# Two mixers of a decoder trunk on one core: modulation units by a quota per task, and six small moves beside them

## The chip, the cores and the metric

One core of one Trainium2 chip. The metric is the device time of one execution, in microseconds (us). The engines are called PE (TensorE), DVE (VectorE), ACT (ScalarE), POOL (GpSimd) and SP (SyncE, which here only issues DMAs).

## What is computed

Two layers on 256 tokens of width 1024, all in fp32. Each layer normalises x, scales and shifts it by a conditioning vector (the modulation), runs three kinds of attention side by side, lifts and gates them, projects them and adds the result to x. Then comes a channel mixer: a dense SwiGLU of width 2816 in layer 0, in layer 1 eight experts of width 3584, of which each token takes two. The modulation of a layer is six vectors, `c @ w_mod`:

```python
def rms_norm(x, g):
    xf = x.astype(jnp.float32)
    y = xf * lax.rsqrt(jnp.mean(xf * xf, axis=-1, keepdims=True) + EPS)
    return (y * g.astype(jnp.float32)).astype(x.dtype)
```

## The kernel before

The kernel keeps x in SBUF and streams all weights once. SP loads them in a fixed order, one unit of 512 KB after the other, into a ring of six slots (`raw`). For accuracy each fp32 weight unit is split: ACT writes the high part `w_hi` (L954), DVE the low part `w_lo` (L1813), and PE multiplies in three passes (L1203, L1204, L1205: high by high, low by high, high by low). A unit may be split up to three slots ahead of the one that PE consumes.

A layer is: norm, **mixer**, norm, channel mixer. The mixer is a list of operations written out by `mixer_ops`. Every engine walks the same list and does its share of each entry. Around twenty attention tasks, t0 to t19, this list holds products that have nothing to do with the task (units of `qk`, `v`, `gate`, `lift`), which fill PE while the softmax of the task runs elsewhere. A task goes: PE makes the scores (L1400, L1407), DVE adds the bias rows and finds the maximum (L1886), ACT takes the exponential (L1009), DVE makes the sums' reciprocals and scales (L1893 to L1923), PE turns the probabilities (L1420), ACT (L1017) and DVE (L1908) copy them as `prob_t`, PE makes the values (L1445), PE turns the output (L1454), ACT and DVE split it (L1021, `ot_lo` L1938). ACT copies the v columns out of PSUM as `vals` (L983). Tasks 2, 4, 6 and 8 end with `norm_out`, whose inverse root DVE takes by three Newton steps (L1763 to L1767).

Into that list a second one is woven: **modulation units**. Each is one 512 KB unit of `w_mod` that neither ACT nor PE touches: DVE multiplies it by the conditioning vector and adds it to `mod` (L1823). There are 48 of them in mixer 0 (for parts (0,1), (0,2) and (1,0)) and 32 in mixer 1. When the 16 units of a part are done, a **sum** for each of its rows follows (`mod_sum`): PE sums over the partitions into PSUM bank 7 (`sum_part`, L1466), and ACT (`copy_part`, L872) or DVE (`scale_part`, L1830) reads it out. Everything small goes through bank 7 (turned outputs, forget gates, sums), and each user waits until the one before was read (`misc_read`). Where the units stand was set by weights: nothing before t3, then 3 parts behind each unit of v, gate and lift, 2 behind scores and values, none behind qk.

**POOL** loads the bias rows of tasks 8 and up as three DMAs of 768 KB (L840) and one of 128 KB (L843), each behind a wait for the scores of a task. `small_parameters` (ACT L957, DVE L1838) splits the forget gate's weights and makes lambda; both engines do it at the first scores.

**Norms.** `norm_factors` (L1747) calls `newton` on the two sums of a token pair of tiles (128x2), then scales a diagonal (`diag`, L1758), which PE multiplies x by. Each of the nine Newton instructions ends in a wait for itself (`step`). It is called at norm 0 to 3 and at the end, and at `norm_out`.

**Dense block.** ACT runs it as a hardware loop (L1066) over 10 pairs of blocks of the 22. Each pass splits weights (L1050), and applies Silu (L1058). The functions of ACT come in tables, loaded by ACT_TABLE_LOAD.

Of the kernel before, what the change touches and what calls it, by code (L numbers as in the profile page):

```python
# [26 lines left out]
ALU = mybir.AluOpType  # L27
ACT = mybir.ActivationFunctionType
# [4 lines left out]
NT = S // P  # L33
# [59 lines left out]
        self.src, self.shape, self.mod, self.beside = src, shape, mod, beside  # L93


def mixer_ops(l, w):


# [61 lines left out]
    ops = qk(0) + va  # L160
# [24 lines left out]
    woven, done = [], 0  # L185
    if l + 1 == DEPTH:
        woven.append(("gain", None, dict(src="norm_ffn_g", l=l)))
    last = max(i for i, o in enumerate(ops) if o[0] == "turn_merged") - 8

    begin = next(i for i, o in enumerate(ops) if o[0] == "scores" and o[2]["t"] == 3)  # L190
    spare = [(i > begin) * {"qk": 0, "v": 3, "gate": 3, "lift": 3, "scores": 2, "values": 2}.get(o[0], 0) for i, o in enumerate(ops[:last])]
    for i, o in enumerate(ops):
        woven.append(o)
        if i < last:
            upto = len(todo) * sum(spare[:i + 1]) // sum(spare)
            woven += todo[done:upto]
            done = upto
    assert done == len(todo)
    if l + 1 == DEPTH:
        woven.append(("gain", None, dict(src="final_norm_g", l=0)))  # L200
# [156 lines left out]
def trunk(nc, x_in, c, norm_mix_g, norm_ffn_g, w_mod, b_mod, w_in, b_forget, lam_q1, lam_k1, lam_q2, lam_k2,  # L357
# [24 lines left out]
    with ExitStack() as ctx:  # L382
# [415 lines left out]
        def _(pool):  # L798
# [35 lines left out]

            pool.wait_ge(bias_rows, 16)
            for gr in range(G + 1):
                pool.wait_ge(scores_done, 4 + gr)
                r = 2 * A_HEADS + gr
                if gr < G:
                    pool.dma_start(bias[:, r:2 * A_HEADS + G * B_HEADS:G, :], toeplitz(2 * A_HEADS + gr * B_HEADS, B_HEADS))\  # L840
                        .then_inc(bias_late, 16)
                else:
                    pool.dma_start(bias[:, N_BIAS:N_BIAS + 1, :], toeplitz(N_BIAS, 1)).then_inc(bias_late, 16)  # L843
# [21 lines left out]
        def _(act):  # L865
# [99 lines left out]
            def mixer(l):  # L965
                _, ops = plan.segments[f"mix{l}"]
                for kind, unit, a, ahead in ops:
# [12 lines left out]
                    elif kind == "v" and a["last"]:  # L980
                        for i in range(NT):
                            tile_done(act, i, unit, a)
                            A(vals[:, i, a["dst"]:a["dst"] + a["width"]], ps[:, i, 0:a["width"]], copy)\  # L983
                                .then_inc(bank_read[i], 1)
                    elif kind == "gate" and a["last"]:
                        for i in range(NT):
                            tile_done(act, i, unit, a)
                            A(tanh_g[:, i, :], ps[:, i, :], ACT.Tanh, scale=0.5).then_inc(bank_read[i], 1)
                    elif kind == "forget":
                        act.wait_ge(forget_raw, l + 1)  # L990
                        A(ft[0:C_HEADS, :], ps[0:C_HEADS, 7, 0:S], copy).then_inc(misc_read, 1)
                    elif kind == "forget_turn":
                        act.wait_ge(forget_pre, l + 1)
                        A(lf_t[:, 2], lf_t[:, 1], ACT.Exp, scale=-1.0).then_inc(forget_exp, 1)
                        act.wait_ge(forget_exp, l + 1)
                        A(lf_t[:, 2], lf_t[:, 2], ACT.Ln, bias=1.0).then_inc(forget_ln, 1)
                    elif kind == "cumsum":
                        act.wait_ge(cum_mm, l + 1)
                        A(ft[0:C_HEADS, :], ps[0:C_HEADS, 7, 0:S], copy).then_inc(misc_read, 1)
                    elif kind == "mod_sum":  # L1000
                        copy_part(a)
                    elif kind == "scores":
                        pair, i = tasks[a["t"]]
                        if (l, a["t"]) == (0, 0):
                            small_parameters()
                        for half in range(2):
                            act.wait_ge(biased, 2 * a["n"] + half + 1)
                            view = by_map(prob[:, half], maps(pair), i)
                            A(view, view, ACT.Exp, scale=-1.0, bias=stat[:, NMAX + half:NMAX + half + 1],  # L1009
                              accum_out=stat[:, DEN + half:DEN + half + 1]).then_inc(exp_done, 1)  # L1010
                    elif kind == "turn_probs":
                        pair, i = tasks[a["t"]]
                        if a["n"]:
                            act.wait_ge(values_done, a["n"])
                        act.wait_ge(probs_turned, a["turned"] + 1)
                        width = maps(pair) * (i + 1) * P
                        A(prob_t[:, 0, 0:width], flat_scores(0)[:, 0:width], copy).then_inc(pt_low, 1)  # L1017
                    elif kind == "turn_out":
                        _, i = tasks[a["t"]]
                        act.wait_ge(out_turned, a["n"] + 1)  # L1020
                        A(ot_hi[:, a["t"] // 2, i * P:(i + 1) * P], ps[:, 7, 0:P][:, ::-1], copy).then_inc(ot_high, 1)  # L1021
                    elif kind == "turn_merged":
                        turn_high(l, 0.5)
                    elif kind == "out" and a["n"] == 1 and a["k0"] == 2:
                        for i in range(NT):
                            act.wait_ge(x_ready, 8 * l + i + 1)
                            squares(i, 0, hh if l else None)
                        if l:
                            act.wait_ge(col_ready, 8)
                            for kb in range(4):  # L1030
                                router_high(kb)
# [31 lines left out]
                    dense_high(k + 2, it)  # L1063

            def dense():
                with act.Fori(0, DENSE_LOOPS) as it:  # L1066
                    dense_block(0, 2, it)
                    dense_block(1, 5, it)
                k = 2 + 6 * DENSE_LOOPS
# [101 lines left out]
            norm_high(0)  # L1171
            act.dma_start(bias[:, 0:2 * A_HEADS, :], toeplitz(0, 2 * A_HEADS)).then_inc(bias_landed, 16)
            mixer(0)
            norm_high(1)

            act.wait_ge(late_landed, 32)
# [556 lines left out]
        def _(dve):  # L1733
# [26 lines left out]
            def newton(y, h, t):  # L1760


                step(TS(y.bitcast(I32), h.bitcast(I32), -0.5, float(0x5F3759DF - (1 << 22)) - 2.0 ** 31, ALU.mult, ALU.add))  # L1763
                for _ in range(3):
                    step(TT(t, y, y, ALU.mult))
                    step(TT(t, t, h, ALU.mult))
                    step(STT(y, t, 1.5, y, ALU.subtract, ALU.mult))  # L1767

            def scales(n):
                dve.wait_ge(gcol_landed, 16 * 2 * DEPTH)  # L1770
# [82 lines left out]
            def mixer(l):  # L1853
                _, ops = plan.segments[f"mix{l}"]
                for kind, unit, a, ahead in ops:
# [3 lines left out]
                    if kind == "forget_turn":  # L1859
# [6 lines left out]

                        dve.wait_ge(forget_ln, l + 1)
                        STT(lf[:], lf_t[:, 0], 0.0, lf_t[:, 2], ALU.min, ALU.subtract).then_inc(forget_log, 1)
                    elif kind == "mod_sum":
                        scale_part(a)  # L1870
                    elif kind == "scores":
                        pair, i = tasks[a["t"]]
                        n = maps(pair)
                        if (l, a["t"]) == (0, 0):
                            small_parameters()
                        dve.wait_ge(scores_done, a["n"] + 1)
                        if a["t"] == 0:
                            dve.wait_ge(bias_landed, 16)
# [393 lines left out]
```

## Time and profile before

| | us |
|---|---|
| median of 3 runs (lowest, highest) | 1962.36 (1959.42, 1962.71) |
| the profiled execution, as timed | 1960.92 |
| its span in the trace | 1959.1 |
| PE busy | 1881.2 (96%) |
| DVE busy | 1542.3 (79%) |
| ACT busy | 1236.0 (63%) |

The profiled execution is 1.8 us longer than its span and lies within the three runs. In the trace the start takes to 43.5 us, mixer 0 to 391, the second norm to 405.6, the dense block to 590, the third norm to 604, mixer 1 to 938, norm and router to 956.6, the experts and the end the rest.

A page like this is read from the stage, not from the total. The digits of PEclk are the clock that TensorE was granted in tenths of full speed: 0.5 is 1.2 GHz, 1 is 2.4 GHz. A row of the timeline ends with the idle time of its engine before it and who ended that.

### The profile page before, as it was taken

The page shows a single profiled execution, that of the slowest core. Times are in us where ns is not written, and L with a number is a line of the kernel's source. Part 1 is how long each engine was busy: PE and PEld are TensorE (multiplying, and loading weights), DVE is VectorE, ACT ScalarE, POOL GpSimd, SP SyncE. Part 2 cuts the span into 40 slices and gives each one's busy share as a digit, 9 for nine tenths or more (in the row PEclk, how much of TensorE's full clock was granted, in tenths as well). Part 3 has the DMA queues.
Part 4 walks back from the last instruction along what each step waited for, and adds up shares of the span by engine and source line. Part 5 has one row for each costly group of instructions (what it writes and reads, how often), then busy time and mean ns, then how long its engine had stood idle before and what let it go on. Part 6 is the DMA issues. An engine that isn't in the chain of part 4 may idle for free.

```text
span 1959.1 us, 31009 instructions
## 1 busy us (share of the span) xinstructions
PE 1881.2 (96%) x10140; PEld 1592.3 (81%) x10140; DVE 1542.3 (79%) x1995; ACT 1236.0 (63%) x1600; POOL 28.7 (1%) x40
## 2 busy tenths in 40 slices
PE   5999998999999999999999999999999999999996
PEld 3789886789998898877788888888888888888885
DVE  6586687655555866675898998989989899898997
ACT  2544443466545545434687787877878778787784
POOL 2000000000000000000100000000000000000000
PEclk9999998999999999999999999999999999999998
DMA  9696687556664756576499998999999999899992
GB/s 294 179 285 178 194 275 262 172 172 186 188 193 131 214 154 202 186 252 240 155 390 355 352 379 316 388 364 338 379 319 384 375 328 382 317 387 372 330 379 101
DMA packets 325509, 541.11 MB, mean 276 GB/s; under 512 B 20499, under 2 KB 137673, under 8 KB 325433
## 3 DMA queue, kind: packets, MB, share of 16 engines
q1 hardware_dynamic: 318354, 534.85, 79.3%
q10 hardware_dynamic: 6056, 2.66, 0.5%
q0 software_dynamic: 1024, 2.61, 0.5%
q8 instruction: 46, 0.75, 0.2%
q14 instruction: 29, 0.24, 0.0%
HBM read 538.96 MB, written 1.09 MB: 276 GB/s over the span
## 4 chain that ended last, share of the span: by engine, by line
PE 87%; DVE 7%; issue 2%; ACT 2%; DMA 1%; SPq 0%; DVEq 0%; ACTq 0%
PE ps L1203 26%; PE ps L1205 25%; PE ps L1204 25%; PE ps L1445 2%; DVE mod L1823 2%; PE ps L1400 1%; DVE w_lo L1813 1%; PE ps L1606 1%; PE ps L1583 1%; DMA raw<-in_w_in 1%; DMA raw<-in_w_mod 1%; PE ps L1420 1%; ACT w_hi L954 1%; DVE lifted L1951 1%; DVE merged L1954 1%
## 5 line engine op out<-in xcount | busy, mean ns | idle before, releaser
L2068 DVE TENSOR_TENSOR e_lo<-e_raw,e_hi 128x1024 fp32r<-128x1024 f32 x672 | 786.4, 1221 | 26.6 <-ACT e_hi L1095 9.9
L1095 ACT ACTIVATE e_hi<-e_raw 128x1024 fp32r<-128x1024 f32 x672 | 704.2, 1062 | 153.2 <-PE ps L1205 153.2
L1203 PE MATMUL ps<-e_hi,xg_hi 128*128 128x512 f32 x896 | 354.3, 395 | 1.4 <-DVE e_lo L2068 0.8
L1205 PE MATMUL ps<-e_hi,xg_lo 128*128 128x512 f32 x896 | 349.3, 390 | 0.0
L1204 PE MATMUL ps<-e_lo,xg_hi 128*128 128x512 f32 x896 | 348.9, 389 | 0.0
L1813 DVE TENSOR_TENSOR w_lo<-raw,w_hi 128x1024 fp32r<-128x1024 f32 x184 | 219.6, 1199 | 105.9 <-ACT w_hi L954 102.4
L1203 PE MATMUL ps<-ht_hi,w_hi 128*128 128x256 f32 x864 | 249.6, 289 | 8.9 <-ACT vals L983 5.1
L1204 PE MATMUL ps<-ht_lo,w_hi 128*128 128x256 f32 x864 | 245.6, 284 | 0.0
L1205 PE MATMUL ps<-ht_hi,w_lo 128*128 128x256 f32 x864 | 245.6, 284 | 0.0
L954 ACT ACTIVATE w_hi<-raw 128x1024 fp32r<-128x1024 f32 x184 | 189.1, 1035 | 87.0 <-PE ps L1205 48.1
L1205 PEld LDWEIGHTS ps<-e_hi,xg_lo 128*128 128x128 f32 x896 | 168.2, 188 | 36.0
L1203 PEld LDWEIGHTS ps<-e_hi,xg_hi 128*128 128x128 f32 x896 | 168.3, 188 | 35.8 <-ACT xg_hi L1149 1.4
L1204 PEld LDWEIGHTS ps<-e_lo,xg_hi 128*128 128x128 f32 x896 | 168.4, 188 | 33.3
L1203 PEld LDWEIGHTS ps<-ht_hi,w_hi 128*128 128x128 f32 x864 | 166.7, 193 | 16.0 <-issue 9.0
L1203 PE MATMUL ps<-e_hi,he_hi 128*128 128x512 f32 x448 | 174.9, 390 | 1.4 <-DVE he_lo L2077 1.4
L1205 PE MATMUL ps<-e_hi,he_lo 128*128 128x512 f32 x448 | 174.4, 389 | 0.0
L1204 PE MATMUL ps<-e_lo,he_hi 128*128 128x512 f32 x448 | 174.3, 389 | 0.0
L1204 PEld LDWEIGHTS ps<-ht_lo,w_hi 128*128 128x128 f32 x864 | 167.0, 193 | 0.8
L1205 PEld LDWEIGHTS ps<-ht_hi,w_lo 128*128 128x128 f32 x864 | 166.8, 193 | 0.0
L1203 PE MATMUL ps<-w_hi,ht_hi 128*128 128x512 f32 x384 | 159.6, 416 | 5.4 <-DVE w_lo L1813 3.8
L1204 PE MATMUL ps<-w_lo,ht_hi 128*128 128x512 f32 x384 | 152.2, 396 | 0.0
L1205 PE MATMUL ps<-w_hi,ht_lo 128*128 128x512 f32 x384 | 152.2, 396 | 0.0
(246 smaller groups left out, 2311.5 us busy)
## 6 DMA issues: line engine op xcount, KB each, us to landing
e_raw<-in_w_exp_gate SPq DMA_DIRECT2D x224, 512.0 KB, 5.4
e_raw<-in_w_exp_up SPq DMA_DIRECT2D x224, 512.0 KB, 6.0
e_raw<-in_w_exp_down SPq DMA_DIRECT2D x224, 512.0 KB, 5.3
raw<-in_w_in SPq DMA_DIRECT2D x136, 512.0 KB, 5.1
raw<-in_w_mod SPq DMA_DIRECT2D x96, 512.0 KB, 5.2
raw<-in_w_ff_gate SPq DMA_DIRECT2D x22, 512.0 KB, 4.6
raw<-in_w_ff_up SPq DMA_DIRECT2D x22, 512.0 KB, 4.0
raw<-in_w_ff_down SPq DMA_DIRECT2D x22, 512.0 KB, 4.4
```

The source lines that it names most:

```text
L954: A(unit_view(w_hi, u.hl, u), unit_view(raw, u.raw, u), copy).then_inc(high_done, 1)
L1095: A(e_hi[:, hl, :], e_raw[:, slot, :], copy).then_inc(e_high, 1)
L1203: mm(dst, lhs[0], rhs[0], start=start, stop=False)
L1204: mm(dst, lhs[0], rhs[1], start=False, stop=False)
L1205: return mm(dst, lhs[1], rhs[0], start=False, stop=stop)
L1400: last = mm(dst, qkt[rows, pair % 2, m, (NT - 1 - i) * P:(NT - i) * P], qkt[rows, pair % 2, 3 + m, 0:K], start=True, stop=pair < 7)
L1420: last = pe.transpose(flat_scores(half)[:, at_:at_ + P], prob[:, half, m * S + kb * P:m * S + (kb + 1) * P], ident[:])
L1445: last = mm(dst, prob_t[:, half, at_:at_ + P], vals[:, kb, col:col + width], start=s_ == 0, stop=s_ == len(steps) - 1)
L1583: last = pe.transpose(ps[:, 2, j * P:(j + 1) * P], h_e[:, j * P:(j + 1) * P], ident[:])
L1813: TT(unit_view(w_lo, u.hl, u), unit_view(raw, u.raw, u), unit_view(w_hi, u.hl, u).bitcast(F32), ALU.subtract).then_inc(low_done, 1)
L1823: STT(acc, raw[:, u.raw, :], cs[:, kb:kb + 1], acc, ALU.mult, ALU.add).then_inc(mod_used, 1)
L2068: TT(e_lo[:, k % HE, :], e_raw[:, k % RE, :], e_hi[:, k % HE, :].bitcast(F32), ALU.subtract)\
```

## The change

1. `QUOTAS` gives each task a number of modulation units. They stand singly behind the first units of fill of that task, from t0 on. In mixer 0 the counts per task go from 0,0,0,1,4,2,1,2,1,1,1,2,2,3,3,5,3,5,4,8 to 1,1,1,1,2,2,3,3,3,3,3,3,3,3,3,2,3,2,3,3; in mixer 1 from 0,0,0,1,3,1,1,1,1,1,1,1,3,2,0,3,2,4,3,4 to 1,1,1,1,1,1,2,2,2,2,2,2,2,2,2,2,2,1,1,2.
2. Sums stand where a task's scores are written out, or ahead of the next modulation unit. In mixer 0 the two of part 1 now come at the end of t8 (they were at t12). In mixer 1 the four of part 1 come in one piece behind the scores of t11 (they were spread over t13 to t15), the two of part 2 in one piece behind a lift of the end.
3. POOL issues the bias rows at scores 1 to 4, not 4 to 7.
4. `small_parameters` moves from the first scores into the first v group.
5. Newton: `TS` on each tile by itself with two pointer scalars, two in a row and one wait for both: 12 instructions and 6 waits where there were 9 and 9.
6. The first pass of the dense loop is written out on ACT, and a Silu of one column stands ahead of norm 1 on ACT, so the tables are loaded there and no more in the loop.

```diff
+QUOTAS = ((1, 1, 1, 1, 2, 2, 3, 3, 3, 3, 3, 3, 3, 3, 3, 2, 3, 2, 3, 3),
+          (1, 1, 1, 1, 1, 1, 2, 2, 2, 2, 2, 2, 2, 2, 2, 2, 2, 1, 1, 2))
...
+    for t, n in enumerate(units):
+        spots = places[t][:10]
+        for k in range(n):
+            i = spots[k * len(spots) // n]
+            after[i] = after.get(i, 0) + 1
...
+        if o[0] == "scores":
+            while done < len(todo) and todo[done][0] == "mod_sum":
+                woven.append(todo[done])
+                done += 1
+        for _ in range(after.get(i, 0)):
+            while todo[done][0] == "mod_sum":
+                woven.append(todo[done])
+                done += 1
+            woven.append(todo[done])
+            done += 1
...
-                pool.wait_ge(scores_done, 4 + gr)
+                pool.wait_ge(scores_done, 1 + gr)
...
+                        if l == 0 and a["dst"] == 0:
+                            small_parameters()
...
-                with act.Fori(0, DENSE_LOOPS) as it:
+                dense_block(0, 2)
+                dense_block(1, 5)
+                with act.Fori(1, DENSE_LOOPS) as it:
...
+            A(stat[:, 60:61], ident[:, 0:1], ACT.Silu)
             norm_high(1)
...
-                    step(TT(t, y, y, ALU.mult))
-                    step(TT(t, t, h, ALU.mult))
-                    step(STT(y, t, 1.5, y, ALU.subtract, ALU.mult))
+                    both([TS(t[:, i:i + 1], y[:, i:i + 1], y[:, i:i + 1], h[:, i:i + 1], ALU.mult, ALU.mult) for i in range(NT)])
+                    both([TS(y[:, i:i + 1], t[:, i:i + 1], 1.5, y[:, i:i + 1], ALU.subtract, ALU.mult) for i in range(NT)])
+
+            def both(done):
+
+                for ins in done:
+                    ins.then_inc(dve_step, 1)
+                count[0] += len(done)
+                dve.wait_ge(dve_step, count[0])
```

DVE in mixer 0, task 19, from the scaling of its outputs to the copy of its turned probabilities, before:

```order
L1923 TENSOR_SCALAR o_tok<-ps,stat 128x64 x2
L1813 TENSOR_TENSOR w_lo<-raw,w_hi 128x512
L1823 SCALAR_TENSOR_TENSOR mod<-raw,cs,mod 128x1024 x2
L1813 TENSOR_TENSOR w_lo<-raw,w_hi 128x1024
L1823 SCALAR_TENSOR_TENSOR mod<-raw,cs,mod 128x1024
L1938 TENSOR_TENSOR ot_lo<-ps,ot_hi 128x128
L1908 COPY prob_t<-ps 128x256
```

and after the change (the lines of DVE are 35 further down):

```order
L1958 TENSOR_SCALAR o_tok<-ps,stat 128x64 x2
L1848 TENSOR_TENSOR w_lo<-raw,w_hi 128x512
L1858 SCALAR_TENSOR_TENSOR mod<-raw,cs,mod 128x1024
L1848 TENSOR_TENSOR w_lo<-raw,w_hi 128x1024
L1973 TENSOR_TENSOR ot_lo<-ps,ot_hi 128x128
L1943 COPY prob_t<-ps 128x256
```

Three modulation units stood ahead of the copy, now one.

ACT in mixer 1, the exponentials of t11 and what follows, before:

```order
L1009 ACT_TABLE_LOAD
L1009 ACTIVATE prob,stat<-prob,stat 128x768 x2
L954 ACTIVATE w_hi<-raw 128x1024
L978 ACTIVATE qkt<-ps 128x256
L954 ACTIVATE w_hi<-raw 128x1024
```

and after, where PE has the four sums directly behind those scores:

```order
L1034 ACT_TABLE_LOAD
L1034 ACTIVATE prob,stat<-prob,stat 128x768 x2
L897 ACTIVATE mod<-ps 128x512 x4
L979 ACTIVATE w_hi<-raw 128x1024
L1003 ACTIVATE qkt<-ps 128x256
```

The four copies of sums now stand ahead of the weight splits, and behind the exponentials.

DVE in a norm, from the start of Newton to the diagonal, before:

```order
L1763 TENSOR_SCALAR stat<-stat 128x2
L1765 TENSOR_TENSOR stat<-stat 128x2
L1766 TENSOR_TENSOR stat<-stat 128x2
L1767 SCALAR_TENSOR_TENSOR stat<-stat 128x2
L1765 TENSOR_TENSOR stat<-stat 128x2
L1766 TENSOR_TENSOR stat<-stat 128x2
L1767 SCALAR_TENSOR_TENSOR stat<-stat 128x2
L1765 TENSOR_TENSOR stat<-stat 128x2
L1766 TENSOR_TENSOR stat<-stat 128x2
L1767 SCALAR_TENSOR_TENSOR stat<-stat 128x2
L1758 TENSOR_SCALAR diag<-ident,stat 128x128 x2
```

and after:

```order
L1792 TENSOR_SCALAR stat<-stat 128x2
L1794 TENSOR_SCALAR stat<-stat 128x1 x2
L1795 TENSOR_SCALAR stat<-stat 128x1 x2
L1794 TENSOR_SCALAR stat<-stat 128x1 x2
L1795 TENSOR_SCALAR stat<-stat 128x1 x2
L1794 TENSOR_SCALAR stat<-stat 128x1 x2
L1795 TENSOR_SCALAR stat<-stat 128x1 x2
L1787 TENSOR_SCALAR diag<-ident,stat 128x128 x2
```

Nine instructions on both tiles at once have become twelve on one tile each, in six pairs.

## Rows read from the trace of the kernel before

**Rows 1.** Windows: us, busy us (instructions) of PE, PEld, DVE, ACT, POOL; PEclk, DMA share, GB/s.

```profile
114.22:129.18 14.96, 11.91 (x72) 10.59 (x72) 12.41 (x32) 7.28 (x14) 0.83 (x1) 0.89 1.10 330
...
129.18:138.86 9.68, 9.68 (x80) 9.44 (x80) 7.45 (x26) 4.89 (x12) 0.56 (x1) 1.00 0.97 273
...
138.86:149.29 10.43, 10.30 (x84) 9.80 (x84) 8.59 (x18) 5.83 (x13) 0.00 (x0) 1.00 0.68 186
...
149.29:161.03 11.74, 11.74 (x103) 11.55 (x103) 9.21 (x27) 5.86 (x12) 0.00 (x0) 1.00 0.76 227
...
283.00:363.00 80.00, 70.66 (x307) 54.68 (x307) 58.81 (x85) 30.20 (x52) 0.00 (x0) 0.94 0.73 250
...
832.00:905.00 73.00, 67.95 (x309) 52.15 (x307) 51.77 (x79) 30.06 (x51) 0.00 (x0) 1.00 0.67 223
...
956.60:1959.10 1002.50, 983.71 (x4560) 817.25 (x4560) 913.98 (x892) 775.02 (x807) 1.81 (x1) 0.99 0.94 345
```

**Rows 2.** Timeline of PE: start, us, instruction, idle before it and who ended that.

```profile
70.96 0.50 PE L1203 MATMUL ps<-w_hi,ht_hi 128*128 128x512 f32 x1 [1.03 <-DVE w_lo L1813]
...
120.81 0.36 PE L1203 MATMUL ps<-ht_hi,w_hi 128*128 128x256 f32 x1 [2.92 <-ACT vals L983]
...
299.63 0.76 PE L1203 MATMUL ps<-w_hi,ht_hi 128*128 128x512 f32 x1 [0.84 <-DVE lifted L1951]
...
311.48 0.63 PE L1445 MATMUL ps<-vals,prob_t 128*128 128x64 f32 x4 [1.72 <-issue]
...
327.15 1.08 PE L1445 MATMUL ps<-vals,prob_t 128*128 128x64 f32 x8 [2.52 <-issue]
...
671.49 0.35 PE L1203 MATMUL ps<-ht_hi,w_hi 128*128 128x256 f32 x1 [2.23 <-ACT vals L983]
```

**Rows 3.** Windows at the lowered clock, columns as in rows 1.

```profile
121.60:125.00 3.40, 3.40 (x19) 3.40 (x18) 3.02 (x5) 1.55 (x2) 0.00 (x0) 0.50 1.12 294
...
312.80:319.60 6.80, 6.80 (x16) 4.89 (x17) 2.42 (x8) 1.69 (x5) 0.00 (x0) 0.50 0.72 268
...
910.10:916.90 6.80, 6.80 (x24) 5.83 (x24) 1.78 (x4) 0.00 (x0) 0.00 (x0) 0.50 0.98 334
```

**Rows 4.** Timeline of DVE in mixer 0, tasks 17 to 19.

```profile
292.36 3.67 DVE L1823 SCALAR_TENSOR_TENSOR mod<-raw,cs,mod 128x1024 f32<-128x1024 f32 x3
...
296.15 0.41 DVE L1908 COPY prob_t<-ps 128x256 f32<-128x256 f32 x1
...
321.11 0.69 DVE L1813 TENSOR_TENSOR w_lo<-raw,w_hi 128x512 fp32r<-128x512 f32 x1 [4.00 <-ACT w_hi L954]
...
326.64 0.41 DVE L1908 COPY prob_t<-ps 128x256 f32<-128x256 f32 x1
```

**Rows 5.** Timeline of DVE, small operations: task 3, norm 1, norm_out.

```profile
107.26 0.22 DVE L1896 SCALAR_TENSOR_TENSOR stat<-stat,neg_lam 128x1 f32<-128x1 f32 x1
...
391.65 0.17 DVE L1763 TENSOR_SCALAR stat<-stat 128x2 int32<-128x2 int32 x1
...
393.62 0.48 DVE L1758 TENSOR_SCALAR diag<-ident,stat 128x128 f32<-128x128 f32 x2
...
667.64 0.61 DVE L1933 SCALAR_TENSOR_TENSOR o_tok<-o_tok,stat,subg 128x128 f32<-128x128 f32 x2
```

**Rows 6.** Timeline of ACT at the entry of the dense block, then of PE.

```profile
401.91 1.28 ACT L1050 ACT_TABLE_LOAD   x1
...
405.57 0.38 PE L1203 MATMUL ps<-ht_hi,w_hi 128*128 128x256 f32 x1 [1.83 <-DVE w_lo L1836]
```

**Rows 7.** Timeline of PE at the sums of mixer 0.

```profile
218.54 1.02 PE L1466 MATMUL ps<-mod,ones 128*128 128x512 f32 x2
...
220.25 0.33 PE L1454 MATMUL ps<-ident,o_tok 128*128 128x128 f32 x1 [0.69 <-ACT mod L872]
```

**Rows 8.** Timeline of mixer 1, task 11: scores on PE, exponential on ACT.

```profile
740.55 1.57 PE L1400 MATMUL ps<-qkt 64*128 64x256 f32 x12
...
744.11 0.92 ACT L1009 ACTIVATE prob<-prob,stat 128x768 f32<-128x768 f32 x1
```

More of the change, by code:

```diff
@@ L187, in mixer_ops @@
         woven.append(("gain", None, dict(src="norm_ffn_g", l=l)))
-    last = max(i for i, o in enumerate(ops) if o[0] == "turn_merged") - 8
-    begin = next(i for i, o in enumerate(ops) if o[0] == "scores" and o[2]["t"] == 3)
-    spare = [(i > begin) * {"qk": 0, "v": 3, "gate": 3, "lift": 3, "scores": 2, "values": 2}.get(o[0], 0) for i, o in enumerate(ops[:last])]
+    units = QUOTAS[l]
+    t = -1
+    places = {}
+    for i, o in enumerate(ops):
+        t = o[2]["t"] if o[0] == "scores" else t
+        if t >= 0 and o[0] in ("qk", "v", "gate", "lift", "values"):
+            places.setdefault(t, []).append(i)
+    after = {}
+    for t, n in enumerate(units):
[3 more added lines that the diff above has]
+            after[i] = after.get(i, 0) + 1
+    last = places[19][9]
     for i, o in enumerate(ops):
         woven.append(o)
[L194 to L197, printed above, removed]
+        if o[0] == "scores":
[8 more added lines that the diff above has]
+            done += 1
+        if i == last:
+            woven += todo[done:]
+            done = len(todo)
     assert done == len(todo)
@@ L1003, in mixer @@
                         pair, i = tasks[a["t"]]
-                        if (l, a["t"]) == (0, 0):
-                            small_parameters()
                         for half in range(2):
@@ L1868, in mixer @@
                         STT(lf[:], lf_t[:, 0], 0.0, lf_t[:, 2], ALU.min, ALU.subtract).then_inc(forget_log, 1)
+                    elif kind == "v" and a["k0"] == 4 and a["dst"] == 0 and l == 0:
+                        small_parameters()
                     elif kind == "mod_sum":
@@ L1873, in mixer @@
                         n = maps(pair)
-                        if (l, a["t"]) == (0, 0):
-                            small_parameters()
                         dve.wait_ge(scores_done, a["n"] + 1)
```

## The prediction, made before the changed kernel ran

> **What bounds the kernel now.** I read the windows by stage first, then the idle rows of PE, then what DVE and ACT had in their queues ahead of each. PE is the bound: in the experts it is busy for 983.71 of 1002.50 us [rows 1] and in the dense block all the time, and the change touches neither stage's work on PE. So what can be won lies in the two mixers and at the norms, where PE waits: 80.00 - 70.66 = 9.3 us late in mixer 0 and 73.00 - 67.95 = 5.1 us late in mixer 1 [rows 1], and two waits of 2.92 and 2.23 us at task 5 of each mixer [rows 2]. The reader is to see that these waits follow no shortage of DVE on average (58.81 of 80 us busy) but one of order: a copy that PE needs stands behind three modulation units in a row of 3.67 us [rows 4]. The second loss is the clock: four stretches at 0.50, that is 1.2 GHz (the fourth, of 3.4 us at 299.1, is like the first in [rows 3]), in which a product takes twice its time, so that each costs half of its length, 1.7 or 3.4 us.
>
> I make the sum against the profiled execution, 1960.9 us. The median of the runs is 1.4 us above it, and I put the difference onto the median.
>
> **Tasks 4 to 8 of mixer 0.** Before, three to four units stood in a row at task 4, and the softmax of task 5 came late by them; now there are two, singly. The wait of 2.92 at 120.81 [rows 2] and the stretch at half clock behind it (3.40 / 2 = 1.7, [rows 3]) go: -4.6 us. But the quota then fills tasks 5 to 8. A unit costs DVE 1.2 us (three in 3.67, [rows 4]), and DVE waits some 0.8 us per task for ACT's exponentials (an estimate from its idle rows). Task 5: 12.41 + 0.8 = 13.2 against PE's 11.91. Task 6: 7.45 + two more units of 1.2 + 0.8 = 10.7 against 9.68. Task 7: 8.59 + 2.4 + 0.8 = 11.8 against 10.43. Task 8: 9.21 + 2.4 + 0.8 = 12.4 against 11.74 [rows 1]. The overhangs are 1.3, 1.0, 1.4 and 0.7, together +4.4. The lower end is 0, as DVE may run two units ahead of PE and catch up in task 9; I take 4.2, since the same sort of overhang is what shows as a wait at task 5 now. Net -0.4 (range -4.6 to +2.0, with a fall of the clock in it).
>
> **Sums of mixer 0.** Two sums now stand in one piece. How two users of bank 7 follow each other shows at 218.54: PE starts the sum, and the next user of the bank starts at 220.25 after 0.69 of idling, released by ACT's copy [rows 7]. So a chained sum takes 1.7 us where its own work takes 0.45 (half of the four matmuls' spacing, 1.02 for two of them less their overlap): 1.26 of waiting. The waits of 0.69 go and one of 1.26 comes: +0.6.
>
> **small_parameters and bias rows.** The first softmax no longer has the small operations ahead of it, and PE has two waits in task 0, of 1.01 and 1.03 (the second in [rows 2]): up to -2.0. But DVE now stands in the v group until ACT has made lambda, which it does behind its copies of `vals`, and the next weight split is queued behind that wait; a modulation unit of 1.2 comes to task 0 as well. I take +1.5 for both, net -0.5 (-2.0 to +1.0). The bias rows land earlier, beside a DMA share of 0.76 and less, and are first needed at task 8: nothing; in return tasks 5 and 6, now at 330 and 273 GB/s [rows 1], have room for the weights of the added units, six ring slots in 10 us (315 GB/s). POOL has nothing queued behind them that PE waits for.
>
> **Late tasks of mixer 0.** From task 15 on there stood 25 units, now 13. Task 17's three in a row (292.36, [rows 4]) end at 296.03, right before the copy at 296.15 on which the values wait. With two less there, 1.46 of waiting for the values and 0.84 at 299.63 [rows 2] go, and the fall to half clock at 299.1 (1.7) with them: -4.0. Task 18 keeps its units and stays full: the wait of 1.72 at 311.48 shrinks, another comes, +0.4. Task 19: the copy at 326.64 loses two units ahead of it, so 2.4 of the 2.52 at 327.15 go [rows 2]; and of what else is idle in this stage a wait for `ot_lo` behind a unit, 1.2. Together -7.2. The fall of 6.80 at 312.8 costs 3.4 [rows 3]. It comes 1.3 after a wait of 1.72, but no fall follows the longer wait at 327.15, so I take half: -1.7 (0 to -3.4).
>
> **Dense entry.** ACT loads a table for 1.28 us at 401.91, then splits the first weights, loads the second table, and PE waits 1.83 for the low part [rows 6]. The new load lies in front of norm 1's scaling, where ACT waits for the diagonals; PE makes products to keep busy there. -1.28. The other 19 loads of the loop lie under PE's full stretch: nothing.
>
> **Newton.** Nine instructions run at 0.196 apart: (393.62 - 391.65 - 0.20) / 9. How a pair goes shows in two rows. With no pointer, `diag` takes 0.48 for two of 0.28: 0.20 apart. With a pointer scalar, `o_tok` takes 0.61 for two of 0.35: 0.26 apart, an overlap of 0.09 [rows 5]. A 128x1 operation with a pointer (L1896 at 107.26) takes 0.22 [rows 5], and the next one, which waits for it, starts 0.26 after it. So a new pair is 0.22 - 0.09 + 0.26 = 0.39, an iteration of two pairs 0.78 where three steps took 0.59: +0.19, or **+0.58 per call**. The lower end is -0.1, if an operation with pointers is no longer than one without (0.17 - 0.08 + 0.196 per pair). PE waits for Newton five times: at norm 0 (DVE is busy in a chain there, +0.3), norm 1, 2, 3 and the end. Four times 0.55 and 0.3 are +2.5, with norm 1 among them. The calls in `norm_out` are in the queues counted above.
>
> The `diag` pair, whose second starts 0.20 after the first of 0.28, shows that two without a wait between them overlap. The Trainium skill speaks against this part: "VectorE: DVE Perf Modes", section "Rules for kernel authors", says of chained operations to minimise their count, not their semaphores, since the pipe drains after each anyway. By that rule the pairs would save nothing and each of the twelve would cost its full step; the rival below prices that.
>
> **Mixer 1.** Task 5: two units and one stood ahead of the softmax of task 5, now singly: the 2.23 at 671.49 [rows 2] goes, -2.2. The **four sums behind the scores of t11** are a new wait: scores start at 740.55 and take 1.57, so the first sum runs at about 742.0. ACT reads it only after the exponentials, the second of which starts at 744.11 and ends at about 745.05 [rows 8]. The second sum starts at 745.7, the third at 747.4, the fourth at 749.1, by 1.71 a step [rows 7], and products go on at 749.6: 7.6 us for 1.8 us of work. That is +5.8; the first wait of it, 3.2, is longer than the 2.92 before a fall of the clock, so +1.7 more (0 to 3.4). The **two sums behind the lift** wait for DVE's read, which stands behind four operations of 0.7 (lifted and merged, two each) and a weight split: +2.6, less 0.8 of bubbles at their places now: +1.8. Late tasks: 8 units where 16 stood; five waits at tasks 18 and 19 of 0.34 to 1.41, which make 4.0 of the 5.1 [rows 1], go: -4.0. The fall at 910.1 [rows 3] lies behind them; I leave it. Together +3.1.
>
> **Sum.** -0.4 + 0.6 - 0.5 - 7.2 - 1.7 - 1.3 + 2.5 + 3.1 = **-4.9**: 1956.0 in the profiled execution, **1957.5** for the median.
>
> **Rivals.**
> - *Nothing crowds.* DVE's run-ahead swallows tasks 5 to 8 (-4.2), the falls at 312.8 and 910.1 go (-1.7 and -3.4), and none comes at the sums (-1.7): -4.9 - 11.0 = -15.9, 1946.5, or 1948 with Newton's ends. For it: tasks 1 to 8 have hardly a wait of PE but at 5 now. Against it: DVE's demand is above PE's time in four tasks in a row. 0.20.
> - *The second of a pair starts only when the first has ended*: twelve steps of 0.26, as behind L1896, are 3.1 against 1.77, +1.35 per call and not +0.58, so five calls at +0.77 more, +3.9: 1961.4. Against it: the `diag` pair. 0.07. It is what the rule of the Trainium skill on "VectorE: DVE Perf Modes" named above would bring.
> - *The ring.* Six slots in 10 us at tasks 6 and 7 may not come: at the 273 GB/s of task 6 [rows 1], 3.15 MB take 11.5 us where PE needs 9.7 and 10.4, and so in the tasks behind, +1.5 each over four: +6, 1963.5. PE would wait for ACT `w_hi`, and that for a DMA. 0.13.
> - *The late waits aren't the units'.* DVE idles for 4.00 us before 321.11 until ACT has split a weight [rows 4], and only then come the units of task 19: if the copies were late because their queue started late, the late gains of both mixers (7.2 + 4.0) and the fall (1.7) stay away. That is +12.9: 1970. It is slower by the bound once 8.8 us of them are lost. Against it: at task 17 the units end 0.1 us before the copy. 0.15.
> - *It doesn't do what it says*: the order shows the moves done; only the fills' places could differ from the quota, which changes no sum.
>
> **Numbers.** The forecast has 0.45: most of it below 1958.4, 0.12 of it within. A measurement of this kernel can tell 0.2% or 3.9 us. Faster: 0.33 + 0.20 = 0.53. Same: 0.12 + 0.07 + 0.13 = 0.32. Slower: 0.15. The range reaches from the first rival to just over the ring, 1947 to 1966.5; some 0.08 lies below and 0.12 above.
>
> **What would show it.** Right: no wait of PE over 1.5 at task 5; two stretches at half clock less; one chain of waits on ACT `mod` L897 at t11 of mixer 1, some 5.8 us; Newton at 2.55 from its first operation to `diag`, now 1.97; ACT with no load ahead of the dense block. Wrong: PE waits for copies late in mixer 0 as before, or a row of waits on DMA in tasks 6 to 9.

## The result, and the profile after

| | us |
|---|---|
| before, median (lowest, highest) of 9 runs | 1962.36 (1959.42, 1965.44) |
| changed, median (lowest, highest) of 9 runs | 1967.76 (1964.58, 1970.81) |
| changed to before | 1.0027, 95% interval 1.0015 to 1.0038 |
| span of the profiled execution, before and changed | 1959.1, 1967.9 |

The change makes the kernel slower by 5.4 us, 0.27%. The forecast was 1957.5, and the range ended at 1966.5. The profiled executions took 1960.92 and 1969.84 us, the second 2.1 above its median, so what is read from the two traces adds up to 8.8 us and not to 5.4. One of the twelve runs of the kernel with the bias rows moved back, below, took 3161.18 us at a lowered clock and is left out of its ratio; without it its median is 1967.87 and not 1969.03.

Most of what was to be won late in the mixers was won. Windows of the changed kernel, columns as in rows 1, from the scores of task 17 to the end of the attention part with its lifts:

```profile
288.07:360.08 72.01, 68.35 (x301) 53.14 (x301) 47.54 (x75) 29.95 (x51) 0.00 (x0) 0.95 0.62 203
...
843.76:916.04 72.28, 67.72 (x305) 53.13 (x304) 43.66 (x71) 30.07 (x51) 0.00 (x0) 0.98 0.52 168
```

PE is idle for 72.01 - 68.35 = 3.7 us late in mixer 0, where [rows 1] had 9.3. In mixer 1 it is idle for 72.28 - 67.72 = 4.6, where it had 5.1; but 3.4 of the 4.6 are a new wait for a sum, shown below, so the waits that were to go have shrunk to 1.2. In the timeline of PE the waits of 1.72 and 2.52 of [rows 2] are now one of 0.96 (first line), the dense block's entry waits 0.40 where [rows 6] had 1.83 (second line), and task 5 of mixer 1 waits 1.04 and not 2.23 (third line):

```profile
313.10 0.63 PE L1474 MATMUL ps<-vals,prob_t 128*128 128x64 f32 x4 [0.96 <-issue]
...
402.59 0.39 PE L1232 MATMUL ps<-ht_hi,w_hi 128*128 128x256 f32 x1 [0.40 <-DVE w_lo L1871]
...
671.42 0.36 PE L1232 MATMUL ps<-ht_hi,w_hi 128*128 128x256 f32 x1 [1.04 <-ACT vals L1008]
```

What it cost shows above all in three places. First, **task 3 of both mixers**, where PE waited 0.14 us before, and where the clock falls now. Timeline of PE, then the windows of the half clock that follow:

```profile
99.69 0.35 PE L1232 MATMUL ps<-ht_hi,w_hi 128*128 128x256 f32 x1 [2.17 <-ACT vals L1008]
...
649.03 0.36 PE L1232 MATMUL ps<-ht_hi,w_hi 128*128 128x256 f32 x1 [2.16 <-ACT vals L1008]
```

```profile
99.94:103.35 3.41, 3.41 (x18) 3.41 (x18) 3.00 (x7) 1.98 (x3) 0.00 (x0) 0.50 0.20 77
...
649.49:652.90 3.41, 3.41 (x19) 3.41 (x18) 3.00 (x6) 1.77 (x2) 0.00 (x0) 0.50 0.32 91
```

Second, the **four sums behind the scores of t11**. The next lines of the same timeline are the first sum behind the scores and the three that follow, then the last of the two sums behind the lift:

```profile
745.12 1.12 PE L1495 MATMUL ps<-mod,ones 128*128 128x512 f32 x2
...
748.81 2.04 PE L1495 MATMUL ps<-mod,ones 128*128 128x512 f32 x2 [2.56 <-ACT mod L897]
...
751.63 2.04 PE L1495 MATMUL ps<-mod,ones 128*128 128x512 f32 x2 [0.78 <-ACT mod L897]
...
754.45 2.05 PE L1495 MATMUL ps<-mod,ones 128*128 128x512 f32 x2 [0.78 <-ACT mod L897]
...
898.31 1.71 PE L1495 MATMUL ps<-mod,ones 128*128 128x512 f32 x2 [3.37 <-DVE mod L1865]
```

The steps between chained sums are 2.82 us and not the 1.71 of [rows 7], because the clock is at 1.2 GHz for 10.24 us from 748.47 on, so that a sum's own matmuls take twice their time (at the full clock such a step took 1.88, from 764.17 to 766.05 in the trace of the run with the unit of task 2 moved):

```profile
748.47:758.71 10.24, 8.35 (x18) 4.26 (x19) 1.12 (x3) 2.93 (x5) 0.00 (x0) 0.50 0.00 0
...
898.66:902.07 3.41, 3.41 (x8) 2.14 (x7) 1.82 (x2) 0.00 (x0) 0.00 (x0) 0.50 0.48 151
```

Task 11 of mixer 1, from its scores to those of task 12, takes 774.51 - 743.62 = 30.9 us where it took 18.7 (759.29 - 740.55).

Third, **Newton**. The source view of the two new lines gives, for each, the count and the shortest, median and longest duration in ns:

```profile
L1794 DVE TENSOR_SCALAR stat<-stat x78: 263/270/275, 21.5 to 1961.4; 128x1 f32<-128x1 f32 x78
```

```profile
L1795 DVE TENSOR_SCALAR stat<-stat x78: 203/210/216, 22.0 to 1961.9; 128x1 f32<-128x1 f32 x78
```

and the timeline of DVE shows how they follow each other, here at task 2 of mixer 1:

```profile
641.00 1.28 DVE L1858 SCALAR_TENSOR_TENSOR mod<-raw,cs,mod 128x1024 f32<-128x1024 f32 x1
...
642.40 0.17 DVE L1792 TENSOR_SCALAR stat<-stat 128x2 int32<-128x2 int32 x1
...
642.60 0.46 DVE L1794 TENSOR_SCALAR stat<-stat 128x1 f32<-128x1 f32 x2
...
643.09 0.33 DVE L1795 TENSOR_SCALAR stat<-stat 128x1 f32<-128x1 f32 x2
...
643.46 0.45 DVE L1794 TENSOR_SCALAR stat<-stat 128x1 f32<-128x1 f32 x2
...
645.19 0.61 DVE L1968 SCALAR_TENSOR_TENSOR o_tok<-o_tok,stat,subg 128x128 f32<-128x128 f32 x2
```

A pair of L1794 (two pointer scalars) takes 0.49 to the next, one of L1795 (one pointer) 0.37: 0.86 per iteration, where the forecast had 0.78 and the kernel before 0.59. From L1792 to what follows it is 645.19 - 642.40 = 2.79 us, where [rows 5] has 393.62 - 391.65 = 1.97: **+0.82 per call**, forecast +0.58.

### The profile page after: what moved, and what is told of

The parts are those of the page before. It is cut to its first block, busy times and chain, and to the rows that moved or that the text cites. A ratio compares the mean times of both kernels' runs of the same rounds, so it can differ in the third digit from the quotient of the medians.

```text
span 1967.9 us, 31023 instructions
## 1 busy us (share of the span) xinstructions
PE 1886.3 (96%) x10140; PEld 1596.6 (81%) x10140; DVE 1554.2 (79%) x2034; ACT 1210.9 (62%) x1582; POOL 28.7 (1%) x40
## 4 chain that ended last, share of the span: by engine, by line
PE 83%; DVE 10%; ACT 3%; issue 3%; DMA 1%; SPq 0%; DVEq 0%; ACTq 0%
PE ps L1232 25%; PE ps L1234 25%; PE ps L1233 24%; DVE w_lo L1848 2%; DVE mod L1858 2%; PE ps L1474 1%; PE ps L1635 1%; PE ps L1612 1%; ACT prob L1034 1%; PE ps L1429 1%; ACT w_hi L979 1%; DVE stat L1794 1%; DMA raw<-in_w_mod 1%; DVE stat L1795 1%; PE ps L1449 1%
```

## The experiments

All times are medians on a chip that also ran the kernel before; that one's median was 1962.0 in the first set of four, 1960.9 in the second, 1962.8 in the third. So kernels of different sets are compared by their ratios to it: 0.0010 is 1.96 us. The changed kernel stands at 1.0027.

### The changed kernel with one part undone

**Sums apart.** Each sum stands alone behind a unit of fill; no other operation moves.

```diff
-        if o[0] == "scores":
-            while done < len(todo) and todo[done][0] == "mod_sum":
-                woven.append(todo[done])
-                done += 1
+        spot = t_of[i] >= 0 and o[0] in ("qk", "v", "gate", "lift")
+        since += spot
+        if sums and spot and since > 1 and sums[0][0] <= done:
+            woven.append(sums.pop(0)[1])
+            since = 0
```

> The changed kernel with one edit: each sum stands by itself behind a unit of fill, at least two units from the next, so that no sum waits for the read of the one before. Theory (sums chained through bank 7 are the main loss): task 11 of mixer 1 goes from 30.9 us back to about 19, with the fall of the clock there, and the wait of 3.37 us before the last sum goes with the fall behind it, together 12 to 17 us, so about 1953 us, below the kernel before. Rival (PE's idle time only moves: a fall of the clock comes at some other place as often as before): the waits of 2.56 + 3 x 0.8 + 3.4 us go, but the falls stay, 7 to 8 us, 1960 us.

Measured: 1957.92, ratio to before 0.9976 (0.9966 to 0.9986), by the ratios 10.0 us less than the changed kernel. Task 11 of mixer 1 takes 20.5 us, and task 12, which now holds some of the sums, 13.1 for 11.4. In mixer 0 the edit gains nothing: task 8 is 1.9 us shorter and task 9 1.9 longer. The gain lies between the two expectations: the waits went, and the fall of 10.24 us at t11 with them, but one of 6.83 at 910.5 in the profile took the place of two of 3.41.

**The Newton of before.**

```diff
-                    both([TS(t[:, i:i + 1], y[:, i:i + 1], y[:, i:i + 1], h[:, i:i + 1], ALU.mult, ALU.mult) for i in range(NT)])
-                    both([TS(y[:, i:i + 1], t[:, i:i + 1], 1.5, y[:, i:i + 1], ALU.subtract, ALU.mult) for i in range(NT)])
+                    step(TT(t, y, y, ALU.mult))
+                    step(TT(t, t, h, ALU.mult))
+                    step(STT(y, t, 1.5, y, ALU.subtract, ALU.mult))
```

> The changed kernel with the Newton of before (nine operations on 128x2). Theory: the new form costs 0.83 us a call, five calls lie bare on the path, and those of norm_out add 0.8 each to the waits at tasks 3, 5, 7 and 9: 4 us for the five and 3 to 6 for the eight, so 7 to 10 us less than the changed kernel, about 1959 us. Rival (only the bare five count, since the queue absorbs the others): 4 us less, about 1963.5 us.

Measured: 1958.60, ratio 0.9979 (0.9968 to 0.9990), 9.4 us less than the changed kernel. The wider expectation holds: calls inside `norm_out` count too, though not each in full. PE's wait at task 3 shrinks from 2.17 and 2.16 to these, by the 0.83 of one call, and the clock doesn't fall there. Timeline of PE:

```profile
97.84 0.36 PE L1232 MATMUL ps<-ht_hi,w_hi 128*128 128x256 f32 x1 [1.32 <-ACT vals L1008]
...
638.68 0.35 PE L1232 MATMUL ps<-ht_hi,w_hi 128*128 128x256 f32 x1 [1.35 <-ACT vals L1008]
```

Task 7 of mixer 0 isn't shorter without the new Newton (12.43 for 12.17), and task 9 there by 0.2 only. And a part of the 9.4 is the clock: ahead of 1000 us this trace has 27.3 us at half clock, that of the changed kernel 41.0.

**The unit of task 2 moved to task 12**, in both rows of the quotas: `1, 1, 1, 1` at their start becomes `1, 1, 0, 1`.

> The changed kernel with the modulation unit of task 2 moved to task 12 in both mixers. Theory (a unit ahead of the softmax of task 3 lies bare, as there is no slack at that place): the waits of 2.2 us at task 3 shrink to 1.0 and the fall of the clock behind each goes, 2.4 + 3.4 = 5.8 us less than the changed kernel, about 1962 us; at the least 2.4. Rival (what delays task 3 is the bias rows' transfer or Newton): no change, 1967.5 us.

Measured: 1967.62, ratio 1.0033 (1.0021 to 1.0045): no change. The rival had said so, laying the delay to the bias rows or Newton; Newton's 0.83 is a part of it (the run before), but the trace also shows why the edit did nothing. DVE in mixer 1, still with a unit ahead of Newton:

```profile
644.92 1.28 DVE L1858 SCALAR_TENSOR_TENSOR mod<-raw,cs,mod 128x1024 f32<-128x1024 f32 x1
...
646.12 0.16 DVE L1964 TENSOR_SCALAR stat<-stat 128x2 f32<-128x2 f32 x1
...
646.52 0.45 DVE L1794 TENSOR_SCALAR stat<-stat 128x1 f32<-128x1 f32 x2
```

The list's place is not DVE's: DVE splits up to two units ahead, and a modulation unit that stands between them is taken along. The one ahead of the softmax of task 3 was listed in task 3. Moving the one before it touched nothing there. In mixer 0 the shift also pushed the two sums into task 9, where one now waited 5.15 us at 173.73 with a fall of 6.83 us.

**The unit of task 3 moved to task 1**: the rows now start `1, 2, 1, 0`.

> The changed kernel with the unit of task 3 moved to the end of task 1 in both mixers. The run with the unit of task 2 moved left the wait at task 3 as it was, and its trace shows why: DVE serves the list up to two splits ahead, so the unit that stood ahead of the softmax of task 3 was that of task 3. Theory: with that one gone the wait of 2.15 us shrinks to 0.95 in each mixer and the fall of the clock behind it goes: 2.4 + 3.4 = 5.8 less than the changed kernel, 1962 us. Rival (a wait of 0.95 after Newton is enough for the clock to fall): 2.4 less, 1965.4 us.

Measured: 1963.43, ratio 1.0010 (1.0001 to 1.0019), 3.3 us less than the changed kernel (4.3 by the medians). That is less than the theory's 5.8, though in the traces task 3 is shorter by 2.69 and 2.65; what makes the difference is open. Both waits shrink from 2.2 to 0.96 and 0.97 (timeline of PE), and no fall of the clock follows either:

```profile
98.59 0.36 PE L1232 MATMUL ps<-ht_hi,w_hi 128*128 128x256 f32 x1 [0.96 <-ACT vals L1008]
...
645.38 0.36 PE L1232 MATMUL ps<-ht_hi,w_hi 128*128 128x256 f32 x1 [0.97 <-ACT vals L1008]
```

That is Newton's 0.83 with the 0.14 that was there before. So the wait at task 3 is the sum of one unit (1.2) and one Newton (0.83); either of them alone was followed by no fall of the clock, and the two together by one in both mixers of the changed kernel, 1.7 us each. The other traces bear this out, but for one place: of the ten waits of 2.12 to 2.17 us at task 3 in five kernels, nine have a fall behind them (not that of mixer 1 in the next run), and of the ten waits of 0.93 to 1.35 in five others none.

**Bias rows at scores 4 to 7 again** (`1 + gr` becomes `4 + gr`).

> The changed kernel with the bias rows loaded behind scores 4 to 7 again. Theory (they are hidden either way): no change against the changed kernel, 1967.8 us, within 2 us. Rival (2.4 MB beside the weights of tasks 5 to 8, which now hold the added units, starve the splits): PE waits for a weight split in tasks 5 to 8, 3 us or more longer.

Measured: 1969.03, ratio 1.0028 (1.0016 to 1.0041): no change against the changed kernel (1.0027). Its trace is that of the changed kernel but for the clock: no task of the mixers differs by more than 0.1 us where the clock is the same, yet it has 27.3 us at half clock ahead of 1000 us instead of 41.0, and its span is 4.4 us shorter. So a difference of a few us between two single traces can be the clock's alone.

**small_parameters at the first scores again**, on ACT and DVE.

> The changed kernel with small_parameters at the first scores again. Theory: the wait of 1.45 us in task 0 becomes two of 1.0, to which the unit of task 0 adds up to 1.2: 0.5 to 1.8 us longer than the changed kernel, 1968.3 to 1969.6 us. Rival (the move gained nothing, as DVE's wait in the v group takes as much): no change.

Measured: 1967.92, ratio 1.0026 (1.0017 to 1.0036): no change either. In its profile task 0 is 1.9 us longer (13.43 for 11.51), with a fall of the clock at 71.06 in it, and starts 0.7 earlier. What the move takes out of task 0 is thus 0.2 us beside the clock, less than the noise.

### The kernel before with one part added

**Newton alone.**

```diff
-                    step(TT(t, y, y, ALU.mult))
-                    step(TT(t, t, h, ALU.mult))
-                    step(STT(y, t, 1.5, y, ALU.subtract, ALU.mult))
+                    both([TS(t[:, i:i + 1], y[:, i:i + 1], y[:, i:i + 1], h[:, i:i + 1], ALU.mult, ALU.mult) for i in range(NT)])
+                    both([TS(y[:, i:i + 1], t[:, i:i + 1], 1.5, y[:, i:i + 1], ALU.subtract, ALU.mult) for i in range(NT)])
```

> The kernel before with the new Newton alone. Theory: 0.83 us a call, 4.1 us for the five calls that PE waits for, and 3 to 6 us more where the calls of norm_out stand ahead of a softmax that PE waits for (tasks 3, 5 and 9 of both mixers): 1969 to 1972 us. Rival (the forecast's +0.58 on the five alone): 1965 us.

Measured: 1970.09, ratio 1.0050 (1.0034 to 1.0066): +9.8 us by the ratio, +9.2 by the medians, the same as it brings when it is taken out of the changed kernel. The waits at task 5, 2.92 and 2.23 in [rows 2], have each grown by the 0.8 of a call. Timeline of PE:

```profile
125.67 0.36 PE L1203 MATMUL ps<-ht_hi,w_hi 128*128 128x256 f32 x1 [3.75 <-ACT vals L983]
...
675.93 0.35 PE L1203 MATMUL ps<-ht_hi,w_hi 128*128 128x256 f32 x1 [3.02 <-ACT vals L983]
```

**The table alone.**

```diff
+                dense_block(0, 2)
+                dense_block(1, 5)
-                with act.Fori(0, DENSE_LOOPS) as it:
+                with act.Fori(1, DENSE_LOOPS) as it:
...
+            A(stat[:, 60:61], ident[:, 0:1], ACT.Silu)
             norm_high(1)
```

> The kernel before with the dense block's table moved to the norm, alone. Both theories: 1.3 us less at the entry of the dense block, where PE waits 1.83 now and then 0.5: 1960.7 us, which five rounds may just tell. If ACT's load delayed the norm instead, no change.

Measured: 1960.20, ratio 0.9990 (0.9980 to 1.0000). It agrees with -1.3 us (0.9993), and not with a loss; as the interval reaches 1.0000, it isn't set apart from nothing. What it does is seen in the wait at the dense block, above.

### Together

**All three edits**: sums apart, Newton of before, the unit of task 2 moved.

> The three edits together. If the losses add up: 14 + 8 + 5 less than the changed kernel, about 1942 us. If falls of the clock and crowded tasks share their cost: 18 to 20 less, about 1948 us. In both cases faster than the kernel before by more than 10 us.

Measured: 1948.28, ratio 0.9932 (0.9918 to 0.9946). The first two edits, singly 10.0 and 9.4 off the changed kernel, bring 18.6 here, with the third, which brought nothing: within the intervals they add up.

**A lighter quota.** Besides those edits:

```diff
-QUOTAS = ((1, 1, 1, 1, 2, 2, 3, 3, 3, 3, 3, 3, 3, 3, 3, 2, 3, 2, 3, 3),
-          (1, 1, 1, 1, 1, 1, 2, 2, 2, 2, 2, 2, 2, 2, 2, 2, 2, 1, 1, 2))
+QUOTAS = ((1, 2, 1, 0, 2, 2, 2, 2, 2, 4, 3, 4, 3, 3, 4, 3, 3, 2, 2, 3),
+          (1, 2, 1, 0, 1, 1, 2, 2, 2, 2, 2, 2, 2, 2, 2, 2, 2, 1, 1, 2))
```

> The kernel with all three edits (1948.3 us), its unit of task 3 moved to task 1 in both mixers, and the quota of mixer 0 cut from 3 to 2 at tasks 6 to 8, the units going to tasks 9, 11, 14 and 15. Theory: the two waits of 1.34 us at task 3 go (2.4), the wait of 1.3 at task 7 and part of 2.5 at task 9 go (2 us), and a fall of the clock with them (1.7): 1942 to 1944 us. Rival (tasks 5 to 9 are bound by something else than DVE's load): 1946 us.

Measured: 1942.97, ratio 0.9901 (0.9886 to 0.9917). The waits at task 3 are gone and task 7 is 2.0 us shorter than with three units (10.43 for 12.42): the crowding that the forecast had priced for task 7. But the four units at task 9 stand ahead of the turned output on which the forget gate's product waits, and that wait, 2.53 in the kernel of all three edits, is now

```profile
170.28 0.38 PE L1237 MATMUL ps<-ht_hi,wf_hi 128*6 128x256 f32 x1 [3.70 <-DVE ot_lo L1979]
```

with a fall of the clock at 169.03.

**Fewer at task 9.** From that kernel:

```diff
-QUOTAS = ((1, 2, 1, 0, 2, 2, 2, 2, 2, 4, 3, 4, 3, 3, 4, 3, 3, 2, 2, 3),
-          (1, 2, 1, 0, 1, 1, 2, 2, 2, 2, 2, 2, 2, 2, 2, 2, 2, 1, 1, 2))
+QUOTAS = ((1, 2, 1, 0, 1, 2, 2, 2, 2, 2, 3, 4, 4, 4, 4, 4, 3, 2, 2, 3),
+          (1, 2, 1, 0, 1, 1, 2, 2, 2, 1, 2, 2, 2, 2, 3, 2, 2, 1, 1, 2))
```

> The lighter kernel (1943.0 us) with two units less at task 9 and one less at task 4 of mixer 0, one less at task 9 of mixer 1, the units going to tasks 11 to 15. Theory (units ahead of the turned output on which the forget gate's product waits): the waits of 3.70 and 1.62 us before that product shrink to 1.3 and 0.4 and that of 0.99 at task 5 goes, 4.6 us, and a fall of the clock of 3.4 with them: 1935 to 1939 us. Rival: only a part of the waits moves, 1941 us.

Measured: **1939.09**, ratio to before **0.9883** (0.9861 to 0.9905), the fastest kernel of the study, 0.1 us above the range expected. At that wait PE now stands, in mixer 0 and 1:

```profile
165.59 0.28 PE L1237 MATMUL ps<-ht_hi,wf_hi 128*6 128x256 f32 x1 [1.62 <-DVE ot_lo L1979]
...
700.07 0.28 PE L1237 MATMUL ps<-ht_hi,wf_hi 128*6 128x256 f32 x1 [0.51 <-DVE ot_lo L1979]
```

**The same with the new Newton.**

> That kernel with the new Newton. Theory (the queue absorbs the calls of norm_out where DVE is not full; only the five bare calls count, 0.83 each, and the one at task 3, which has no slack in either mixer): 4.1 + 1.6 = 5.7 us longer than the kernel beside it, up to 8 with a fall of the clock. Rival (every call costs in full as in the kernel before, where it made 9.2): 9 us or more.

Measured: 1949.97, ratio 0.9935 (0.9917 to 0.9953): +10.9 us on the same chip (10.2 by the ratios). The theory's 5.7 fails, and the total is the rival's. Tasks 3 and 5 are longer by 0.81 to 0.85 in both mixers, tasks 7 by 0.52 and 0.53, task 9 by 2.03 and 0.52. In the profile the new waits are:

```profile
97.82 0.35 PE L1237 MATMUL ps<-ht_hi,w_hi 128*128 128x256 f32 x1 [0.96 <-ACT vals L1013]
...
118.73 0.36 PE L1237 MATMUL ps<-ht_hi,w_hi 128*128 128x256 f32 x1 [1.03 <-ACT vals L1013]
...
638.81 0.36 PE L1237 MATMUL ps<-ht_hi,w_hi 128*128 128x256 f32 x1 [0.97 <-ACT vals L1013]
...
659.71 0.35 PE L1237 MATMUL ps<-ht_hi,w_hi 128*128 128x256 f32 x1 [1.03 <-ACT vals L1013]
```

There are thirteen calls, five bare and eight in `norm_out`, and 13 x 0.82 = 10.7 us. That this is the measured total is in part luck. The calls ahead of tasks 3 and 5 cost their full price; those ahead of task 7, and of task 9 in mixer 1, some 0.5, so DVE's queue absorbs about a third of each; those at norms 1 and 2 together cost 1.2 of their 1.6; and of the 2.03 at task 9 of mixer 0 up to 1.7 is a fall of the clock for 3.41 us at 170.25. In the kernel before, with fewer units on DVE, the queue absorbs these four whole: with Newton alone added, tasks 7 and 9 of both mixers keep their lengths to 0.01 us.

## Why the prediction was wrong

**The step that failed most is Newton's.** "PE waits for Newton five times ... +2.5 ... The calls in `norm_out` are in the queues counted above." The price of a call was read from the rows too low, +0.58 for a measured +0.82: a second pointer scalar makes the operation 0.27 us long, and the row I took (L1896, one pointer) is 0.22. The price of a pair with one pointer was right (0.37 for 0.39), that with two wasn't (0.49). The count weighed more: the calls ahead of tasks 3 and 5 of each mixer lie bare on the path as well, nine and not five, and with the units of the quota those ahead of tasks 7 and 9 count in part. Three pairs of kernels show the total, falls of the clock included: 9.4 out of the changed kernel, 9.8 into the kernel before, 10.2 to 10.9 in the last pair. The sign of the step was right, its size is 9.4 for 2.5. What nine calls of 0.82 leave of the 9.8 in the kernel before, 2.4 us, may be the clock's (34.1 us at half clock in that trace for 23.9 before), which isn't shown.

**Tasks 0 to 3 had no term.** The sum began at task 4, with units "singly" from t0 on taken as free, since PE doesn't wait there. But PE had none left at the softmax of task 3. One unit and one Newton in front of it are 1.2 + 0.83, and the clock fell for 3.41 us in each mixer. The run with that unit moved is 3.3 us shorter; at task 3 the traces of before and after part by 3.5 in each mixer. It is the same error as in Newton's count: DVE's idle time in a task was taken for slack, where a queue served in order has slack only as far as the operation that is waited for. These rows in the timeline of PE before the change would have told it:

```profile
648.85 0.39 PE L1205 MATMUL ps<-w_hi,ht_lo 128*128 128x512 f32 x1
649.37 0.36 PE L1203 MATMUL ps<-ht_hi,w_hi 128*128 128x256 f32 x1
```

The first product ends at 649.24 and the next starts at 649.37: 0.14 before rounding. That wait, for the copy of `vals`, which stands behind the exponentials of task 3, says that there is no slack left ahead of them.

The two errors overlap and can't be added: the call and the unit share the falls at task 3, and either edit takes them away. How the miss is spread shows stage by stage, with the cuts at the first scores of the tasks. The last column is half of the difference in time at half clock, the most that the clock can account for; the two traces have five such stretches ahead of 1000 us, 23.9 us, and eight, 41.0 us.

| stage | forecast | traces | of it clock, at most |
|---|---|---|---|
| start, tasks 0 to 2 of mixer 0 | -0.2 | +0.5 | +1.7 |
| task 3 of both mixers | 0 | +7.0 | +3.4 |
| tasks 4 to 16 of mixer 0 | +0.2 | +0.9 | 0 |
| task 17 of mixer 0 to the first scores of mixer 1 | -9.1 | -7.3 | -1.7 |
| tasks 4 to 10 of mixer 1 | -2.2 | +1.9 | 0 |
| tasks 11 to 16 of mixer 1 | +7.5 | +8.2 | +5.1 |
| task 17 of mixer 1 to the end | -1.1 | -2.4 | 0 |
| sum | -4.9 | +8.8 | +8.5 |

Beside the clock, by this estimate, what the change won and what it cost nearly cancel in these two traces; by the run with the bias rows moved back, single falls come and go between executions. The row of mixer 1's tasks 4 to 10 is a third step that had no term: tasks 7, 9 and 10 are longer there by 0.54, 1.62 and 0.97, the last two by waits for DVE's `ot_lo` of 2.12 and 1.24 where 0.43 and 0.26 stood. The wait at task 5 shrank by 1.19 and not by the 2.2 forecast; without the new Newton task 5 is shorter by another 0.83.

**The sums' step was right in place; that its total fits is in part luck.** Forecast for the three places +0.6, +7.5 and +1.8, 9.9 us; apart they cost 10.0 less. In mixer 0 nothing was gained by it, for 0.6. Task 11 of mixer 1 is 12.2 us longer: 1.8 is the sums' own work, which left other tasks, and up to 5.1 the clock, whose fall was 10.24 us long and not 3.4. That leaves 5.2 of waiting for the 5.8 forecast. The last sum waited 3.37, for 2.6, and met a fall of 3.41 that had no term; in return the fall of 6.8 at 910 is now one of 3.4.

**Tasks 4 to 8.** Task 5 of mixer 0 was to lose its wait of 2.92 and keep 1.3 of it; it kept 1.81 and its fall of the clock. Task 7 came out at +1.75 (forecast +1.4), task 8 at +2.73 with a wait of 0.78 for chained sums in it (+0.7 and +0.6), task 6 at 0 (+1.0; DVE served two units in it, not three). Over tasks 4 to 8 the traces part by 6.56 - 4.04 = +2.5 us, for a forecast of +0.2 with the sums. The mechanism stands, as the lighter quota shows at task 7.

**Late tasks.** -7.2 and half a fall were forecast for mixer 0; the changed trace is 4.95 us behind at task 17 and 2.38 ahead at the first scores of mixer 1, a gain of 7.3, of which the dense entry is 1.4 and two calls of Newton are -1.6. That leaves 7.5 for the late tasks with the clock, for 8.9. The fall at 299.1 went, the one of 6.8 stayed (314.98). No run has this gain by itself; it is read from the traces. The wait at task 18 shrank from 1.72 to 0.96. In mixer 1, task 18 alone is 3.3 us shorter, for 4.0.

**Dense entry**: PE's wait there is 1.43 shorter in the trace, for 1.28. **small_parameters** and **bias rows**: no change, for -0.5 and 0.

**The rivals.** The slower case was given 0.15, by a mechanism (late waits not due to units) that the traces refute; the kernel got slower by another. That the second operation of a pair starts only when the first has ended does not happen here: two operations of 0.27 take 0.46, so the second starts 0.19 after the first. The forecast had drawn this rival from "Rules for kernel authors" of the Trainium skill's page "VectorE: DVE Perf Modes". The advice there, to minimise the count of operations, agrees with the outcome, as twelve in pairs cost 0.82 us more than nine in single file; but the twelve were also longer each, and no run parts the two. No ring wait of PE showed.

## What to carry to other kernels

Work laid onto an engine with idle time is free only behind the next operation that somebody waits for. Look, for each place, at what stands ahead of that operation in the queue that serves it (the engine's order, not the list's), and at how long the waiting engine has been idle before it: a wait of 0.1 us is an exhausted slack, not a harmless one. Results that are passed on through one buffer with a read between them are cheap alone and dear in a row; put other work between.

A shorter chain of waits is not a shorter chain of time: measure one iteration of an instruction pair with its operand kinds before thirteen calls depend on it.

## What the runs showed of the hardware

- Small fp32 operations on DVE: 161 ns for 128x2 with no pointer scalar, 210 ns for 128x1 with one, 270 ns for 128x1 with two.
- Two without a wait between them overlap: 0.46 us for two of 0.27, and the one that waits for both starts 0.03 behind their end.
- TensorE's clock fell for 3.41, 6.83 or 10.24 us each time. It fell behind a wait of 2.16 us at task 3 of either mixer, and not behind one of 1.35 or 0.97 at the same place in other kernels; yet a wait of 2.52 in the kernel before, one of 2.15 at that place with the bias rows moved back, and one of 3.75 at task 5 with Newton alone had none behind them, while that of 2.92 at task 5 before had one. Which of two like waits is followed by a fall stays open.
